# Spreading the 64x64 products of an RWKV-7 stage over four quarters of TensorE

**Trace summary.** How to read it: one execution, slowest core, us unless ns; L and a number is a source line. 1 busy time by engine, 2 the same in 40 slices (tenths; PEclk the granted TensorE clock), 3 DMA queues, 4 the chain that set the end, 5 groups by cost and what they waited for, 6 DMA issues and landing times. The chain is left out here.

```text
span 1547.5 us, 31641 instructions
## 1 busy us (share of the span) xinstructions
PE 1472.6 (95%) x13452; PEld 989.4 (64%) x13452; DVE 641.6 (41%) x1489; ACT 457.6 (30%) x971; POOL 53.9 (3%) x57
## 2 busy tenths in 40 slices
PE   7999999999998998999999999999999999997998
PEld 4566675675674576767776745555868778763443
DVE  5565456455543235253443432337341111113664
ACT  4524346246232325041331411122111111112344
POOL 0000000000000000000000000001100101002110
PEclk9999999999998999999999999999999999998999
DMA  6100101101101255353453490034999999995221
GB/s 210 31 30 4 43 18 59 44 5 45 58 12 59 87 166 221 126 206 151 166 192 126 178 358 37 28 134 154 391 351 374 377 375 378 375 394 169 96 91 48
DMA packets 58881, 246.18 MB, mean 159 GB/s; under 512 B 8544, under 2 KB 19312, under 8 KB 48880
## 3 DMA queue, kind: packets, MB, share of 16 engines
q1 hardware_dynamic: 48192, 207.73, 36.2%
q0 software_dynamic: 6176, 22.02, 4.5%
q10 hardware_dynamic: 4368, 14.36, 2.4%
HBM read 209.87 MB, written 29.76 MB: 155 GB/s over the span
## 5 line engine op out<-in xcount | busy, mean ns | idle before, releaser
L535 PE MATMUL banks<-h,w 128*128 128x352 f32 (+1 forms) x528 | 173.2, 476 | 0.0
L535 PEld LDWEIGHTS banks<-h,w 128*128 128x128 f32 x528 | 96.3, 190 | 55.4 <-issue 2.6
L2302 PEld LDWEIGHTS banks<-cache,we 128*128 128x128 f32 x1088 | 123.4, 192 | 11.8 <-issue 7.2
L2302 PE MATMUL banks<-cache,we 128*128 128x96 f32 (+1 forms) x1088 | 124.7, 275 | 3.4 <-DVE cache L2640 3.4
L2640 DVE COPY cache<-banks 128x512 f32<-128x512 f32 (+1 forms) x54 | 31.6, 627 | 219.3 <-PE banks L2281 219.0
L2945 PE MATMUL banks<-we,unT 128*128 128x512 f32 x256 | 111.6, 593 | 1.4 <-DVE unT L2879 1.4
L2224 PE MATMUL banks<-cache,mixed 128*128 128x512 f32 x256 | 111.5, 593 | 1.0 <-PEq L1603 1.0
L1665 PE MATMUL banks<-h,w 128*128 128x352 f32 (+1 forms) x288 | 88.4, 469 | 0.0
L2945 PEld LDWEIGHTS banks<-we,unT 128*128 128x128 f32 x256 | 47.9, 190 | 59.3 <-issue 57.7
L2224 PEld LDWEIGHTS banks<-cache,mixed 128*128 128x128 f32 x256 | 48.0, 190 | 58.5 <-issue 58.5
L2324 PE MATMUL banks<-we,gated 128*96 128x512 f32 (+2 forms) x192 | 79.5, 595 | 0.0
(11 more groups left out here) (459 smaller groups left out, 2461.3 us busy)
## 6 DMA issues: line engine op xcount, KB each, us to landing
we<-in_weg SPq DMA_DIRECT2D x24, 1024.0 KB, 16.0
we<-in_weu SPq DMA_DIRECT2D x24, 1024.0 KB, 20.1
we<-in_wed SPq DMA_DIRECT2D x24, 1024.0 KB, 21.3
cache<-in_vcj SPq DMA_DIRECT2D x4, 5120.0 KB, 15.8
cache<-in_kcj SPq DMA_DIRECT2D x3, 5120.0 KB, 15.9
cache<-in_weg SPq DMA_DIRECT2D x8, 1024.0 KB, 15.8
cache<-in_weu SPq DMA_DIRECT2D x8, 1024.0 KB, 19.2
cache<-in_wed SPq DMA_DIRECT2D x8, 1024.0 KB, 19.9
```

The source lines that it names most:

```text
L535: mm = pe.matmul(out[:, 0:w], w3[:, KIND[q], kd, :], g.uT[:, kd, a:a + w], start=(kd == 0), stop=(kd == KD - 1))
L2302: mm = pe.matmul(bank[6 + u % 2][:, 128 * (2 * a + f):128 * (2 * a + f) + CAPS[e]], weights[load_of[e] % NW][a][:, k, 128 * f:128 * f + 12 ...
```

**Starting point.**

| what | value |
|---|---|
| median of 3 runs | 1549.78 us (1547.73 to 1550.18) |
| span of the profiled execution | 1547.5 us |
| TensorE matmul busy | 1472.6 us (95%) |
| VectorE busy | 641.6 us (41%) |
| ScalarE busy | 457.6 us (30%) |
| mean granted TensorE clock | 0.988 of full speed |

**Task.**

```python
def _wkv_step(S, inp):
    r_t, w_t, k_t, v_t, a_t, b_t = inp
    sa = jnp.einsum('bhvk,bhk->bhv', S, a_t)
    S = S * w_t[:, :, None, :] + sa[..., None] * b_t[:, :, None, :] + v_t[..., None] * k_t[:, :, None, :]
    y = jnp.einsum('bhvk,bhk->bhv', S, r_t)
    return S, y
...
    kk = kk / jnp.maximum(jnp.sqrt(jnp.sum(kk * kk, axis=-1, keepdims=True)), 1e-12)
    xs = tuple(jnp.moveaxis(t, 1, 0) for t in (r_h, d_h, k_h, v_h, -kk, kk * a_h))
    S_fin, ys = lax.scan(_wkv_step, wkv_state.astype(jnp.float32), xs)
```

**Patch.** The factor products (`products_am`), the turned `ar` (`turned`) and the weight products (`wt`) put odd chunks into the other half, so that four quarters of the array are used in turn. The inverse is kept in the halves where its transposition needs 64x64 products with the identity in place of 128x128 transposes; the transposed parts lie in two banks, and one ScalarE copy reads both. `turned` and `wt` are made in two pieces of 8 chunks that use banks 0 and 1 together, in place of three pieces that used them in turn, and the order of `SLOTS` follows. In the steps the product of the inverse and `bv` is split off `step_u` as `step_known`, issued a step ahead, and odd chunks wait for it on a semaphore.

```diff
-        turned_piece = lambda n: (SUBS[n][0], min(SUBS[n][1], NC - SUBS[n][0]))
...
-                 ("gm", 0), ("gm", 0), ("bk", 0), ("v", 0), ("z16", 0), ("turned", 0),
-                 ("gm", 1), ("gm", 1), ("bk", 1), ("v", 1), ("x16", 0), ("t16", 0),
-                 ("gm", 2), ("gm", 2), ("bk", 2), ("v", 2), ("z16", 1), ("turned", 1),
-                 ("gm", 3), ("gm", 3), ("bk", 3), ("v", 3), ("x16", 1), ("turned", 2),
-                 ("gm", 4), ("gm", 4), ("bk", 4), ("v", 4), ("bv", 0), ("bv", 1),
-                 ("bv", 2), ("wt", 0), ("wt", 1), ("wt", 2)]
+                 ("gm", 0), ("gm", 0), ("bk", 0), ("v", 0), ("z16", 0), ("bk", 1),
+                 ("gm", 1), ("gm", 1), ("v", 1), ("bk", 2), ("x16", 0), ("t16", 0),
+                 ("gm", 2), ("gm", 2), ("v", 2), ("bk", 3), ("z16", 1), ("v", 3),
+                 ("gm", 3), ("gm", 3), ("turned", 0), ("turned", 0), ("x16", 1), ("bk", 4),
+                 ("gm", 4), ("gm", 4), ("turned", 1), ("turned", 1), ("v", 4), ("bv", 0),
+                 ("bv", 1), ("bv", 2), ("wt", 0), ("wt", 0), ("wt", 1), ("wt", 1)]
+        PAIRED = ("gm", "turned", "wt")
...
-        xs = lambda hh, c: c - c % 2 + (c + hh) % 2 if c < NC else c
+        xs = lambda hh, c: c - c % 2 + hh if c < NC else c
...
-                        for c in range(c0, c0 + m):
+                        for i in range(8):
+                            c = 8 * z[1] + i
+                            o = CW * (i // 2)
                             for hh in range(2):
-                                    mm = pe.matmul(out[hs(hh), o:o + CW], ar[hs(hh), c, 0, :], g.ident[hs(hh), hs(hh)], start=True, stop=True)
+                                    mm = pe.matmul(bank[i % 2][qs(hh, c), o:o + CW], ar[hs(hh), c, 0, :], g.ident[hs(hh), hs(hh)], start=True, stop=True)
...
-                                    mm = pe.matmul(out[hs(hh), o:o + CW], wt[hs(hh), c, :], xa[j % 2][hs(hh), xs(hh, c), :], start=True, stop=True)
+                                    mm = pe.matmul(bank[i % 2][hs(hh), o:o + CW], wt[qs(hh, c), c, :], xa[j % 2][qs(hh, c), xs(hh, c), :], start=True, stop=True)
+                        made = 2
...
                     group(19)
+                    group(20)
...
+                    for c in range(NC):
+                        for hh in range(2):
+                            mm = pe.matmul(bank[MB[hh]][qs(hh, c), CW * (c // 2):CW * (c // 2) + CW], bk[hs(hh), c, 0, :], ar[hs(hh), c, 0, :], start=True, stop=True)
+                    mm.then_inc(s["b_am"], 1)
                     for sub in range(2):
                         for i in range(8):
                             c = 8 * sub + i
                             for hh in range(2):
-                                pe.matmul(bank[EB[sub]][hs(hh), CW * i:CW * i + CW], ar[hs(hh), c, 0, :], bk[hs(hh), c, 0, :], start=True, stop=True)
-                                o = CW * (xs(hh, c) - 8 * sub)
-                                mm = pe.matmul(bank[MB[sub]][hs(hh), o:o + CW], bk[hs(hh), c, 0, :], ar[hs(hh), c, 0, :], start=True, stop=True)
+                                mm = pe.matmul(bank[(EB, OB)[i % 2][sub]][qs(hh, c), CW * (i // 2):CW * (i // 2) + CW], ar[hs(hh), c, 0, :], bk[hs(hh), c, 0, :],
+                                               start=True, stop=True)
                         mm.then_inc(s["b_am"], 1)
...
-                        for i in range(4):
-                            mm = pe.transpose(bank[EB[sub]][:, 128 * i:128 * i + 128], both(x[:, 8 * sub + 2 * i:8 * sub + 2 * i + 2, :]), g.ident[:, :])
+                        for i in range(8):
+                            c = 8 * sub + i
+                            o = slice(CW * (i // 2), CW * (i // 2) + CW)
+                            for hh in range(2):
+                                mm = pe.matmul(bank[(EB, OB)[i % 2][sub]][hs(hh), o], x[qs(hh, c), xs(hh, c), :], g.ident[qs(hh, c), qs(hh, c)], start=True, stop=True)
...
+                def step_known(j, c):
+                    x = xa[j % 2]
+                    for hh in range(2):
+                        mm = pe.matmul(bank[hh][0:64, 0:E], x[qs(hh, c), xs(hh, c), :], bv[qs(hh, c), c, :], start=True, stop=False)
+                    if c % 2:
+                        mm.then_inc(s["c_known"], 1)
+
                 def step_u(j, c):
                     x = xa[j % 2]
-                    for hh in range(2):
-                        pe.matmul(bank[hh][0:64, 0:E], x[hs(hh), xs(hh, c), :], bv[hs(hh), c, :], start=True, stop=False)
+                    if c % 2:
+                        pe.wait_ge(s["c_known"], NC // 2 * j + c // 2 + 1)
...
                         step_state(jp, c)
+                        if c + 1 < NCH:
+                            step_known(jp, c + 1)
...
-                    act.activation(both(xb[:, 8 * sub:8 * sub + 8, :]), bank[EB[sub]][:, :], ACT.Copy).then_inc(s["b_tev"], 1)
+                    made = g.banks[:, EB[sub]:EB[sub] + 2, 0:4 * CW].rearrange("p o (m t) -> p m o t", t=CW)
+                    act.activation(xb[:, 8 * sub:8 * sub + 8, :].rearrange("p (m o) t -> p m o t", o=2), made, ACT.Copy).then_inc(s["b_tev"], 1)
```

More of the change, by code:

```diff
@@ L588, in slot @@
                     out = bank[x % 2]
-                    if z[0] == "gm" and x % 2:
+                    if z[0] in PAIRED and x % 2:
                         return
@@ L592, in slot @@
                         wait_read(pe, j, x - 2)
-                        if z[0] == "gm":
+                        if z[0] in PAIRED:
                             wait_read(pe, j, x - 1)
@@ L652, in slot @@
                                 o = (c - c0) * CW
-                                mm = pe.matmul(out[hs(hh), o:o + CW], gm[64:128, c, hh, 0:CW], uv[64:128, c, hh, :], start=True, stop=True)
+                                mm = pe.matmul(out[qs(hh, c), o:o + CW], gm[64:128, c, hh, 0:CW], uv[64:128, c, hh, :], start=True, stop=True)
                     else:
-                        c0, m = turned_piece(z[1])
                         if z[0] == "wt":
-                            wait_read(pe, j, at[("turned", z[1])])
-                        for c in range(c0, c0 + m):
+                            pe.wait_ge(free[0], USES * j + at[("turned", z[1])] // 2 + 1)
+                            pe.wait_ge(free[1], USES * j + at[("turned", z[1])] // 2 + 1)
+                        for i in range(8):
+                            c = 8 * z[1] + i
+                            o = CW * (i // 2)
                             for hh in range(2):
-                                o = (c - c0) * CW
                                 if z[0] == "turned":
-                                    mm = pe.matmul(out[hs(hh), o:o + CW], ar[hs(hh), c, 0, :], g.ident[hs(hh), hs(hh)], start=True, stop=True)
+                                    mm = pe.matmul(bank[i % 2][qs(hh, c), o:o + CW], ar[hs(hh), c, 0, :], g.ident[hs(hh), hs(hh)], start=True, stop=True)
                                 else:
-                                    mm = pe.matmul(out[hs(hh), o:o + CW], wt[hs(hh), c, :], xa[j % 2][hs(hh), xs(hh, c), :], start=True, stop=True)
+                                    mm = pe.matmul(bank[i % 2][hs(hh), o:o + CW], wt[qs(hh, c), c, :], xa[j % 2][qs(hh, c), xs(hh, c), :], start=True, stop=True)
+                        made = 2
                     mm.then_inc(s["b_slot"], made)
@@ L799, in inverse_part @@
                             for hh in range(2):
-                                mm = pe.matmul(bank[(EB, OB)[i % 2][sub]][qs(hh, c), o], alow[hs(hh), c, :], x[hs(hh), xs(hh, c), :], start=True, stop=True)
+                                mm = pe.matmul(bank[(EB, OB)[i % 2][sub]][hs(hh), o], alow[qs(hh, c), c, :], x[qs(hh, c), xs(hh, c), :], start=True, stop=True)
                     else:
@@ L806, in inverse_part @@
                             for hh in range(2):
-                                mm = pe.matmul(bank[(EB, OB)[xs(hh, c) % 2][sub]][hs(hh), o], xb[qs(hh, c), c - c % 2 + hh, :], zb[qs(hh, c), c, :], start=True, stop=True)
+                                mm = pe.matmul(bank[(EB, OB)[hh][sub]][qs(hh, c), o], xb[hs(hh), c, :], zb[hs(hh), c, :], start=True, stop=True)
                     mm.then_inc(s["b_" + kind], 1)
@@ L883, in inverse_and_steps @@
                         pe.wait_ge(s["b_init"], 2 * j + 2)
+                    step_known(jp, 0)
                     parts(2)
@@ L998, in slot_out @@
                                 end = act.activation(to, b[64 * i:64 * i + 64, 0:128 * to.shape[1]].rearrange("p (c x) -> p c x", x=128), ACT.Copy)
+                    elif z[0] == "bv":
+                        c0, m = SUBS[z[1]]
+                        end = act.activation(bv[:, c0:c0 + m, :], b[:, 0:m * CW].rearrange("p (c x) -> p c x", c=m), ACT.Copy)
                     else:
-                        c0, m = SUBS[z[1]] if z[0] == "bv" else turned_piece(z[1])
                         if z == ("turned", 0) and j:
```

(53 more changed lines are left out.)

**After the run.** Change in run time: +1.8%.

The change made the kernel slower: 1574.59 us median of 5 runs (1572.66 to 1589.43) against 1549.44 us for the kernel before (5 runs), a ratio of 1.0179 with a 95% interval of 1.0142 to 1.0217. The profiled execution was the slowest of the five, and its mean granted clock was 0.975; the two at 0.988, the mean clock of the kernel before, took 1572.66 and 1573.34 us, so some 24 us of the loss are there at an equal clock.

A forecast was written before the change was run, and what follows sets the result against it. TensorE was taken to set the pace in the recurrence. Factor products 6.9, transposed pairs 2.0 and the first head's turning 0.9, less 1.5 us for the split and waits, gave about 8 us: 1542.0 us, range 1537.0 to 1549.0.

The forecast's parts named there:

- What shortens TensorE's stream shortens the run: In the recurrence, hardly any idle time precedes TensorE's matmuls, so a shorter stream shortens the run unless another engine ends last.
- 2.0 us less for the 20 pairs of transposed parts: Each transposed pair becomes 64 four-quarter records in place of 128-wide transposes taking 1.19 us: 0.1 us less per pair.
- 6.9 us less for the factor products in four quarters: A head's 128 factor-product records should take 2.2 us on four quarters, 1.7 us less, four times.
- The bank exchange at a head's end: Two pieces needing both banks make TensorE wait for ScalarE's copies; taken to eat the other 6 us of savings.
- 1.5 us charged for splitting the product of the inverse and `bv` off the steps and for the waits of odd chunks: In the steps, splitting off the known product and waiting for it in odd chunks removes no work: 1.5 us lost.
- The strongest way to the other side: Exchanges cost 2 us a head beyond the quarters' gain, 32 odd-chunk waits 0.3 us each: 1556 us; slower given 0.10.

**Why the prediction was wrong.**

The forecast was 1542 us, some 8 us faster than the kernel before; the changed kernel took 1574.6 us. The main cause of the measured loss is the transposition by 64x64 identity products. It puts 64 matmul records and weight loads where 8 stood, 40 times, and in the steps TensorE then runs out of instructions. Put into the kernel before alone, it cost 25 us (1573.6 against 1548.6 us); taken out of the changed kernel alone, with all the rest left in, it gave back 21.5 us of 30.6 (1557.7 against 1579.2 us). The products themselves are hardly slower: in a head's steps TensorE is busy for 30.4 to 30.5 us in the kernel before and for 31.0 to 31.9 us with the products in it, while the steps grew from 31 to 32 us to 37 us. What grows is idle time that the profile puts down to issue, with 256 instructions from gap to gap and 3.5 to 4 us for them. These gaps keep time with the queue that brings instructions, in packets of 16.4 KB. With the identity products put into the kernel before, a packet starts 1.0 to 1.5 us after TensorE has resumed and takes 0.9 to 1.4 us, and TensorE resumes after the next gap 1.2 to 1.5 us after the packet has landed. An extra 0.43 us matmul ahead of each transposed part, whose result nobody reads, cost 14.7 us with transposes. With the identity products it left the ratio to the kernel before at 1.016, and the steps at 110.7 us for three heads where they were 110.8: the array had idle time to spare, as an engine short of instructions would.

Point by point:

- **What shortens TensorE's stream shortens the run.** This step failed. The forecast rested on hardly any idle time before matmuls and took array time for the only limit. It read the rate of four-quarter products, 17 ns a record, from bursts of 64 records in the first head, which stand between slower work; it did not count instructions. The kernel before has some 1,900 records in 31 us of steps, about 61 an us; the change asked for 2,350 in the same time, 76 an us. It got about 63, in 37 us.
- **2.0 us less for the 20 pairs of transposed parts.** The size read from the first head was right there: 1.11 us a pair, where transposes took 1.19. The term came out with the other sign, at 21 to 25 us of loss.
- **6.9 us less for the factor products in four quarters.** Right at full clock: 2.03 us where 3.90 stood, in the first head and, in a second trace of the changed kernel, in the second head too. In the first trace the later three heads took 3.57, 3.14 and 3.41 us, because the granted clock was 0.52, 0.60 and 0.63 in them. So that trace shows 1.9 + 0.3 + 0.8 + 0.5, some 3.5 us of gain for all four. The sum had no term for the clock.
- **The bank exchange at a head's end (two pieces that need both banks, in place of three in turn) eats 6 us that the quarters save there.** Right in kind: TensorE waits 0.58 and 0.82 us for ScalarE between the pieces. From the last state product to the next head's factor products, 69.7 us became 70.8 us. What was not foreseen is that the clock often falls behind these waits. In the three traces that have the new exchange, the factor products of six of the nine later heads ran at a clock of 0.50 to 0.68; in the kernel before, and in it with the identity products alone, they take 3.90 us at 1.00 in every head. In the last head the fall reaches the steps: 46.4 us in one execution of the changed kernel and 40.4 us in another, where 32.9 us stood, and 32.9 us at 1.00 with the identity products alone. No run took the exchange alone away, so its share is read from the traces.
- **1.5 us charged for splitting the product of the inverse and `bv` off the steps and for the waits of odd chunks.** Not isolated. With the transposes put back, which leaves this and the exchange in, the steps of the three heads lasted 0.4, 2.3 and 1.0 us more than before, with TensorE's busy time 0.7 to 1.0 us up.
- **The strongest way to the other side** was that these waits and the exchange eat the whole gain and end at 1556 us (its own terms, 8.0 and 9.6 us against 9.8 us of gains, come to 1557.6 us). They, and the rest of the change, do lose about 9 us once the transposes are back (1557.7 us), where a gain of 6 us had been forecast for them. That this lies close to the rival's time is in part luck, since it had no fall of the clock in it; and these parts are not what made the loss large.

Why a packet sets out only after TensorE has begun the 256 instructions before it, and not earlier, stays open: no run changed that.

**What to carry to other kernels.**

Beside array time, count the instructions in a stretch, matmuls and weight loads, over its length: a replacement that takes the same array time with eight times the instructions can starve the engine, and a rate read from a short burst says nothing of a long stretch. Idle time put down to issue, with the same number of instructions from gap to gap whatever the operation, is the sign of it. A cheap test is to add array work that nobody reads: if it costs nothing, the array was not the limit. And where the same instructions take longer in one place than in another, read the granted clock of both places first: it explained the slow factor products here.

**What the runs showed of the hardware.**

- In the steps TensorE, where it was short of instructions, went through 256 of them in 3.5 to 4.0 us, although four-quarter products ran 256 instructions in 2.03 us in the first head, after a long stretch of 352-column matmuls.
- There the packets of 256 instructions came one at a time: 1.0 to 1.5 us from TensorE's resuming to the start of a packet, 0.9 to 1.4 us for it, and 1.2 to 1.5 us from its landing until TensorE resumed after the next gap.
- The same 128 records of 64x64 products took 2.03 us at a granted clock of 1.00 and 3.57 us at 0.52, which followed 3.19 us in which TensorE was busy for 1.64 us.
- In the last head a stretch of three microseconds in which TensorE was busy for 1.36 us came before some 17 us at a granted clock of 0.50, though it was busy throughout the last 16 of these.
